# Hybrid encoder layer on eight cores: halo projections behind the first GLU chunk, and a new order of the first loads

## The edit

The K and V projections of the halo move behind the first GLU chunk of tile 0 (`HALO`), on all engines; blocks 6 and 7 of x are transposed one chunk later; ScalarE squares a block after the evictions of its step. K's weights (`load_w(0)`) are asked for when x block 1 is in, the third weights and the halo blocks of x (`load_x(4)`, `load_x(5)`) when K's weights are in, the first rope table when x block 3 is in. The stores of hT tiles 0 and 1 come later. `hcs` gets a second buffer, in the space of weight slot 9, so weight load 19 moves back with 20 and 21; the store of the last but one hc goes ahead of other loads. The last y block is scaled and stored in two halves.

```diff
...
     if j == 0:
-        return {1: [4, 5], 2: [6], 4: [7], 6: [8], 8: [9]}.get(s, [])
+        return {1: [4, 5], 3: [6], 5: [7], 6: [8], 8: [9]}.get(s, [])
     if j < NT - 1 and s in (1, 2, 3, 5):
         return [6 + 4 * j + (1, 2, 3, 5).index(s)]
     return []
+HALO = (0, 2)
...
         else:
             o.extend([("val", j, s - 2), ("glu", j, s - 2)])
+            if (j, s) == HALO:
+                o.extend([("kh", 0), ("kh", 1), ("vh",)])
             if j == 0:
                 o.append(("vgh", s - 2))
...
             if n < 10:
                 front(n)
-        if (j, s) == (0, 1):
-            o.extend([("kh", 0), ("kh", 1), ("vh",)])
     for j in range(NT):
         o.extend([(kind, j, i) for kind, i in wave1_order(j)])
...
         elif s > 1:
             o.append(("glu", j, s - 2))
+            if (j, s) == HALO:
+                o.extend([("kh", 0), ("kh", 1)])
             if j == 0:
                 o.append(("vgh", s - 2))
-        if (j, s) == (0, 1):
-            o.extend([("kh", 0), ("kh", 1)])
     for j in range(NT):
         o.extend([("cg", j, oc) for oc in range(8)])
...
         if s == 0:
             o.extend([("k", j, 0), ("k", j, 1)])
-        if (j, s) == (0, 1):
+        if (j, s) == HALO:
             o.extend([("kh", 0), ("kh", 1)])
     for t in range(64):
...
         hx = [at(f"hx{i}", Z + 49152 + 8704 * i, [128, NT, 32, 17], BF16) for i in range(2)]
         ys = at("ys", Z + 66560, [128, 32, 128], BF16)
-        hcs = at("hcs", Z + 75264, [128, 4096], BF16)
+        hcs = [at("hcs0", Z + 75264, [128, 4096], BF16), at("hcs1", RING_BASE + 9 * 8192, [128, 4096], BF16)]
         cgs = at("cgs", Z + 83456, [128, 8, 512], BF16)
...
         hx_in = [sem(f"hx_in{i}") for i in range(2)]
         cg_out = [sem(f"cg_out{i}") for i in range(2)]
-        hc_out = sem("hc_out")
+        hc_out = [sem(f"hc_out{i}") for i in range(2)]
         win_in = [sem(f"win_in{i}") for i in range(2)]
         mix_out = [sem(f"mix_out{i}") for i in range(2)]
...
                 b = rbuf(n)
                 e.wait_ge(fin_done, n + 1)
-                e.dma_start(out=y[128 * n:128 * n + 128, :], in_=r[b][:, :]).then_inc(y_out[b], 16)
+                if n < 31:
+                    e.dma_start(out=y[128 * n:128 * n + 128, :], in_=r[b][:, :]).then_inc(y_out[b], 16)
+                else:
+                    e.dma_start(out=y[128 * n:128 * n + 128, 0:1024], in_=r[b][:, 0:1024]).then_inc(y_out[b], 16)
+                    e.wait_ge(fin_done, n + 2)
+                    e.dma_start(out=y[128 * n:128 * n + 128, 1024:2048], in_=r[b][:, 1024:2048]).then_inc(y_out[b], 16)
             load_x(0)
...
             load_x(2)
             load_x(3)
+            e.wait_ge(xin_in[3], 16)
             load_cs0(0)
+            e.wait_ge(w_in_sem[0], 16)
             load_x(4)
             load_x(5)
...
                     if n >= 10:
                         load_xt(n)
-                if (j >= 1 and s == 8 or (j, s) == (0, 9)) and j + 1 < NT:
+                if j >= 1 and s == 8 and j + 1 < NT:
                     store_ht(j + 1)
                 if (j, s) == (0, 7):
                     load_cs0(1)
+                if (j, s) == (0, 9):
                     store_ht(0)
+                if (j, s) == (1, 2):
+                    store_ht(1)
                 if s == 0:
                     e.wait_ge(krope_done, krope_n[("k", j, 1)] + 1)
...
                         if c >= 2 and c < 4:
                             load_hx(c - 2)
-                if (j, s) == (0, 1):
+                if (j, s) == HALO:
                     e.wait_ge(krope_done, krope_n[("kh", 1)] + 1)
                     e.dma_start(out=kt_d[:, :, 0:128], in_=khst[:, :, 0:128]).then_inc(halo_out, 16)
...
             def store_hc(c):
                 e.wait_ge(trb_done, 4 * (c + 1))
-                e.dma_start(out=hc_d[:, :, c, :].rearrange("t p x -> p t x"), in_=hcs[:, :].rearrange("p (t x) -> p t x", t=NT)).then_inc(hc_out, 16)
+                e.dma_start(out=hc_d[:, :, c, :].rearrange("t p x -> p t x"), in_=hcs[c % 2][:, :].rearrange("p (t x) -> p t x", t=NT)).then_inc(hc_out[c % 2], 16)
             for j in range(NT):
+                if j == NT - 1:
+                    store_hc(j - 1)
                 load_ht(j + 1)
                 if j == NT - 1:
...
                     e.wait_ge(halo_out, 64)
                     load_win(0)
-                if j > 0:
+                elif j > 0:
                     store_hc(j - 1)
                 e.wait_ge(cgate_done, 8 * j + 4)
                 e.dma_start(out=cg_d[j, :, 0:4, :], in_=cgs[:, 0:4, :]).then_inc(cg_out[0], 16)
                 if j == NT - 1:
-                    e.wait_ge(hc_out, 16 * 7)
+                    e.wait_ge(hc_out[0], 64)
+                    e.wait_ge(hc_out[1], 48)
                     e.wait_ge(pe_unit, unit_value[("cg", NT - 1, 5)])
                     e.dma_start(out=hcp[:, 0:7, :], in_=hc_d[0, :, 0:7, :]).then_inc(hcp_in, 16)
                     e.wait_ge(trb_done, 4 * j + 1)
-                    e.dma_start(out=hcp[:, 7, :], in_=hcs[:, 0:512]).then_inc(hcp7_in, 16)
+                    e.dma_start(out=hcp[:, 7, :], in_=hcs[j % 2][:, 0:512]).then_inc(hcp7_in, 16)
                     store_hc(j)
                 e.wait_ge(cgate_done, 8 * j + 8)
...
                 load_hx(j + 2)
-            e.wait_ge(hc_out, 128)
+            e.wait_ge(hc_out[1], 64)
             load_win(1)
             e.wait_ge(cg_out[0], 128)
...
             store_y(31)
             for b in range(3):
-                e.wait_ge(y_out[b], 16 * len(r_users[b]))
+                e.wait_ge(y_out[b], 16 * (len(r_users[b]) + (1 if b == rbuf(31) else 0)))
         @block.gpsimd
...
             for n in range(4):
                 rms_pow(n)
-                if n == 1:
-                    e.wait_ge(xin_in[2], 16)
+                if n == 0:
+                    e.wait_ge(xin_in[1], 16)
                     load_w(0)
                 if n == 2:
                     e.wait_ge(xin_in[3], 16)
                     load_w(1)
+            e.wait_ge(w_in_sem[0], 16)
             load_w(2)
             for j, s in W0_ORDER:
...
                         load_w(RING + s)
             for j in range(NT):
-                if j < 6:
+                if j < 5:
                     e.wait_ge(pe_unit, unit_value[("cg", j, 0)])
                     load_w(14 + j)
                 if j == NT - 1:
+                    e.wait_ge(hc_out[1], 64)
+                    e.wait_ge(hcp7_in, 16)
+                    load_w(19)
                     load_w(20)
                     load_w(21)
...
                 load_tc(j + 4)
             e.wait_ge(hcp_out, 16)
-            e.wait_ge(hcp7_in, 16)
             for L in range(22, NSLOT):
                 load_w(L)
...
                     project(("val", j, s - 2), wt, 0, hT[j % 2], 0, 512)
                     project(("glu", j, s - 2), wt, 128, hT[j % 2], 0, 512)
+                    if (j, s) == HALO:
+                        e.wait_ge(ht_done, 12)
+                        for kc in range(2):
+                            project(("kh", kc), weights(0), 128 * kc, hTe, 0, 256)
+                        value_blocks(("vh",), weights(1), hTe, 0)
                     if j == 0:
                         glu_halo(s - 2, wt)
...
                     if n < 10:
                         transpose_x(n)
-                if (j, s) == (0, 1):
-                    e.wait_ge(ht_done, 12)
-                    for kc in range(2):
-                        project(("kh", kc), weights(0), 128 * kc, hTe, 0, 256)
-                    value_blocks(("vh",), weights(1), hTe, 0)
             for j in range(NT):
                 e.wait_ge(ht_in[j % 2], 16 * (j // 2 + 1))
...
                 rms_scale(n)
             for j, s in W0_ORDER:
-                for n in scaled_fronts(j, s):
-                    rms_square(n)
                 if s == 0:
                     for kc in range(2):
...
                 else:
                     half_tanh(("glu", j, s - 2), 0, 512, glu_tanh)
+                    if (j, s) == HALO:
+                        for kc in range(2):
+                            swap_halves(("kh", kc), 256)
+                        v_copy(("vh",), vhst[:, :, :])
                     if j == 0:
                         half_tanh(("vgh", s - 2), 32, 32, glu_tanh)
-                if (j, s) == (0, 1):
-                    for kc in range(2):
-                        swap_halves(("kh", kc), 256)
-                    v_copy(("vh",), vhst[:, :, :])
+                for n in scaled_fronts(j, s):
+                    rms_square(n)
                 for n in scaled_fronts(j, s):
                     rms_scale(n)
...
                 e.wait_ge(cve_done, 8 * c + 8)
-                e.wait_ge(hc_out, 16 * c)
+                if c >= 2:
+                    e.wait_ge(hc_out[c % 2], 16 * (c // 2))
+                elif c == 1:
+                    e.wait_ge(pe_unit, unit_value[slot_last_fill(9)])
```

(13 more changed lines are left out.)

## The computation

```
def mixer_layer(x, norm_g, w_in, w_dw, b_dw, ln_g, ln_b, w_pw, sink, w_out):
    h = rms_norm(x, norm_g)                       # x: rows x 2048
    z = h @ w_in                                  # to 5632 columns
    c_val, c_glu, c_gate, q, k, v, a_gate = jnp.split(z, split_points, axis=-1)
    q, k = apply_rope(q, pos), apply_rope(k, pos) # 8 heads of q, 2 of k and v
    conv_out = conformer_conv(c_val, c_glu, w_dw, b_dw, ln_g, ln_b, w_pw) * jax.nn.silu(c_gate)
    attn_out = banded_sink_attention(q, k, v, sink) * jax.nn.silu(a_gate)   # +-128 rows
    return x + jnp.concatenate([conv_out, attn_out], axis=-1) @ w_out
# conformer_conv: val * sigmoid(glu), 31 taps by channel, layer norm, silu, @ w_pw
# at the end: rms_norm(y, final_norm_g)
```

## The kernel as it stood

| | |
|---|---|
| median of 3 runs | 2070.11 us (2069.61 to 2071.58) |
| profiled execution | 2069.5 us, span of its slowest core 2067.9 us |
| spans of the 8 cores | 2056.9 to 2067.9 us |
| mean granted TensorE clock, by core | 0.992 to 0.995 |
| TensorE (PE) busy | 1998.9 us, 97% of the span |
| VectorE (DVE) busy | 1297.7 us, 63% |
| ScalarE (ACT) busy | 984.0 us, 48% |
| DMA queues, share of 16 engines | 37.9% hardware (SyncE), 10.6% software (GpSimd) |

### Profiler output for the unedited kernel

The page is one execution under the profiler, slowest core; times in us unless marked ns, Lnnn a source line. Parts: engine busy times, 40 slices in busy tenths (PEclk is TensorE's granted clock), DMA queues, the critical chain, the costliest instruction groups (busy, mean ns, idle before and its releaser), DMA issues.

```text
span 2067.9 us, 33428 instructions; the slowest of 8 cores (2056.9 to 2067.9 us)
## 1 busy us (share of the span) xinstructions
PE 1998.9 (97%) x10784; PEld 984.0 (48%) x10784; DVE 1297.7 (63%) x1870; ACT 984.0 (48%) x1856; POOL 145.0 (7%) x231
## 2 busy tenths in 40 slices
PE   5899999999999999989999999999899999999998
PEld 3554555455444555534445555554444444444443
DVE  3446556655635465468887888788665675566563
ACT  4332342234101111148998888888753444345331
POOL 1000000000141133000000000000000000000000
PEclk9999999999999999999999999999999999999999
DMA  9785654564295787641115121214654534543333
GB/s 221 181 229 176 218 187 149 177 223 169 86 207 177 210 232 208 178 152 50 49 52 148 37 88 52 88 47 109 168 187 158 182 139 159 183 155 148 147 129 136
DMA packets 80919, 309.68 MB, mean 150 GB/s; under 512 B 8176, under 2 KB 42096, under 8 KB 56688
## 3 DMA queue, kind: packets, MB, share of 16 engines
q1 hardware_dynamic: 74992, 269.79, 37.9%
q0 software_dynamic: 5760, 37.75, 10.6%
HBM read 242.63 MB, written 102.50 MB: 167 GB/s over the span
## 4 chain that ended last, share of the span: by engine, by line
PE 89%; DMA 5%; DVE 3%; issue 1%; ACT 1%; SPq 0%; DVEq 0%; POOLq 0%; ACTq 0%; POOL 0%
PE bank L898 52%; PE bank L999 21%; PE bank L986 5%; PE bank L907 3%; DMA xin<-xs 2%; PE bank L945 2%; PE bank L953 2%; PE bank L935 2%; DMA hc_d<-hcs 1%; DMA ws<-wsl 1%; PE bank L973 1%; PE bank L974 1%; DMA hx_d<-S 1%; PE bank L926 1%; PE bank L925 1%
## 5 line engine op out<-in xcount | busy, mean ns | idle before, releaser
L898 PE MATMUL bank<-hT,ws 128*128 128x512 bf16 x5376 | 1202.3, 381 | 16.1 <-DVE ag L1369 6.6
L898 PEld LDWEIGHTS bank<-hT,ws 128*128 128x128 bf16 x5376 | 524.2, 98 | 634.6 <-issue 31.4
L1104 ACT ACTIVATE th<-bank 128x512 f32<-128x512 f32 x200 | 116.0, 580 | 611.9 <-PE bank L898 578.3
L999 PE MATMUL bank<-ws,mixC 128*128 128x512 bf16 x1024 | 241.9, 379 | 0.4 <-DVE mixC L1472 0.4
L999 PE MATMUL bank<-ws,mixM 128*128 128x512 bf16 x1024 | 241.9, 379 | 0.0
L1173 ACT ACTIVATE junk<-r 128x512 bf16<-128x512 f32 x128 | 79.9, 624 | 283.9 <-DVE r L1483 256.6
L1483 DVE TENSOR_TENSOR r<-r,bank 128x512 f32<-128x512 f32 x128 | 86.9, 684 | 128.0 <-PE bank L999 127.1
L999 PEld LDWEIGHTS bank<-ws,mixC 128*128 128x128 bf16 x1024 | 100.1, 98 | 121.5 <-issue 0.9
L999 PEld LDWEIGHTS bank<-ws,mixM 128*128 128x128 bf16 x1024 | 100.2, 98 | 120.8
L1309 DVE SCALAR_TENSOR_TENSOR hst<-th,bank 128x512 bf16<-128x512 f32 x64 | 43.8, 685 | 178.7 <-ACT th L1104 178.7
L1115 ACT ACTIVATE P<-sc,nm 128x385 bf16<-128x385 f32 x256 | 154.8, 609 | 2.6 <-DVE nm L1392 1.1
(11 more groups left out here) (109 smaller groups left out, 1858.8 us busy)
## 6 DMA issues: line engine op xcount, KB each, us to landing
xin<-xs SPq DMA_DIRECT2D x32, 1024.0 KB, 8.6
ws<-wsl POOLq DMA_DIRECT2D x32, 1024.0 KB, 14.0
hT<-ht_d SPq DMA_DIRECT2D x16, 2048.0 KB, 12.4
r<-xs SPq DMA_DIRECT2D x32, 1024.0 KB, 5.3
y<-r SPq DMA_DIRECT2D x32, 1024.0 KB, 3.8
ht_d<-hT SPq DMA_DIRECT2D x8, 2048.0 KB, 6.6
xn_d<-xn SPq DMA_DIRECT2D x24, 512.0 KB, 4.5
xt<-xn_d SPq DMA_DIRECT2D x96, 128.0 KB, 4.2
```

Source lines behind the costliest of these rows:

```text
L898: ins = e.matmul(pb[:, 0:n], lhsT=w3[:, k, col:col + 128], rhs=src[:, k, t0:t0 + n], start=(k == 0), stop=(k == 15))
L999: ins = e.matmul(pb[:, :], lhsT=(mixC, mixM)[kh][j % 2][:, k, blk * 128:blk * 128 + 128], rhs=w8[:, k, :], start=(kh == 0 and k == 0), sto ...
L1104: e.activation(out=t[:, 0:n], in_=banks[bank_of[key]][:, c0:c0 + n], func=AF.Tanh, scale=0.5).then_inc(done, 1)
```

## Forecast, written ahead of the run

It took TensorE to bound the kernel, so only waits TensorE itself ends give time back: 6.1 + 3.4 + 3 - 4 + 6 + 1 = 15.5 us, so 2055 us, between 2048 and 2065, with chance 0.86 of faster.

## On the chip

The kernel now needs 0.76% less time.

The changed kernel took 2053.74 us (median of 5 runs) against 2070.11 us before: a ratio of 0.9924, 95% interval 0.9909 to 0.9938, so 16.4 us faster. The predicted time was 2055 us.

The account below looks back on a forecast made before the run.

Parts of the forecast that it names:

- The halo projections: First tile: K's halo projection waits 3.74 us for hTe, V's 2.31 us for an eviction; the move removes 6.1 us.
- slow matmuls: First tile: the two halo projections ran 5.32 and 5.18 us against about 3.5 each; some 3.4 us more gained.
- The new load order: Start: x2 and x3 share transfers with K's weights, halo x blocks come later, so K or halo transposes may wait: minus 4 us.
- The weights: First tile: two later waits for weights, 4.8 us, and a slowed chunk; hT store and halo blocks leave room: 3 of 7.5 us.
- The second projection: Two hcs buffers take the 2.4 us cgs wait, earlier hc store shortens the 7.2 us squares wait: about 6 us together.
- The 2.4 us wait for cgs: At the second projection: TensorE's wait for cgs, to be removed by the two hcs buffers, within the 6 us.
- The end: End of kernel: half of the 2.35 us final scaling overlaps its store, gaining 1 us.
- The way to a slower kernel: Start: halo blocks land some 20 us later, TensorE waits for their transposes, every weight slips: 2076 us; chance of slower 0.05.

## Afterwards

### Why the prediction was right in its sum, and where its steps were wrong

**The main cause.** The change made the kernel 16.4 us faster on the slowest core, 13.3 us on the median core of the profiled executions. Of the 13.3 us, 7.3 us came in the first tile, 5.6 us between the convolution and the scores, and 1.0 us at the very end, with 0.6 us lost between. The parts that name the change, the halo projections behind the first GLU chunk and the new order of the first loads, gained next to nothing together: with both undone the kernel took 2054.2 us against 2053.74 us, and its first tile ended at 132.7 us against 132.0 us. The gain is that of the side parts. In the first tile it is the later hT stores and the later x blocks with ScalarE's squares behind the evictions, and either suffices: with both parts as before the change the tile ended at 139.3 us, with early stores alone at 132.3 us, with early blocks and squares alone at 133.3 us (the last two with the halo place and the load order undone). Behind the convolution it is weight loads 19 to 21, held until the hc stores have landed: with the second buffer and the early store both undone and only the loads still late, the stretch from the last convolution matmul to the first score matmul stayed at 44.4 us, where it was 50.0 us before.

**The halo projections, predicted as 6.1 us of waits (for hTe, and for the eviction of V) and 3.4 us of slow matmuls.** The waits and the slow matmuls did go: the two projections take 3.66 us each and wait for nothing. But only 4.6 us of it is owed to their new place (the first tile ends at 132.7 us with the old place and 128.1 us with the new one, both with the old load order). The rest, the wait for the eviction of V and the slow matmuls behind it, is owed to the later blocks and the squares behind the evictions, as the prediction itself said of the eviction: it came back, 2.19 us and 5.32 instead of 3.66 us, when these were undone too, on top of the halo place and the load order. And what came back moved the end of the tile by 0.6 us only, since TensorE then waited less for weights; so this wait could not be counted at its full length.

**The new load order, predicted as a loss of 4 us.** Right: with the old order put back the kernel took 2050.3 us and its first tile ended 3.9 us earlier (2.4 us at the least against other profiles of the same first tile). K hardly starts earlier for having its weights asked for first (32.88 against 32.93 us), since it also waits for the last x block; and the halo blocks, asked for only when K's weights are in, make TensorE stand 4.79 us at their transposes.

**The weights, predicted as 3 us of 7.5.** About right in size: the stretch from the first GLU chunk to the end of the tile, without the halo projections, fell from 72.8 to 76.1 - 7.0 = 69.1 us, 3.7 us. The prediction gave it to the room left by the hT stores and the halo blocks. With early hT stores alone, nothing is lost (132.3 against 132.7 us), nor do the early x blocks alone cost more than 0.6 us. The prediction did not have the later x blocks among the reasons, nor that each of the two covers for the other.

**The second projection, predicted as 6 us by two hcs buffers and an earlier store.** The size was right (5.6 us, behind the convolution), the cause was wrong. One buffer, the old order of the store, and both together each left that stretch at 44.4 us, against 50.0 us before. What did it were the later weight loads, which the prediction did not mention: with weight loads before and after it, the store of 1 MB took 25.6 us (11.7 us without them), VectorE waited 15.86 us for its buffer, ScalarE 18.07 us for VectorE, and TensorE then 5.10 us for the first squares; with these loads behind the store, VectorE waited 1.95 us for the same one buffer. This is shown by elimination: with buffer and order undone, the loads are all that differs here from the kernel before. The loads alone were not put back, so whether a second buffer or the early store would have cured it with the loads left early stays open.

The 2.4 us wait for cgs, which the prediction took off for the second buffer, was not removed: 1.8 us on the slowest core. VectorE's timeline of the changed kernel shows what it hangs on:

```profile
633.95 0.69 DVE L1357 SCALAR_TENSOR_TENSOR cgs<-th,bank 128x512 bf16<-128x512 f32 x1 [12.37 <-DMA hx_d<-S]
```

It is the start of the convolution stage, where VectorE waits 12.37 us for the stores of S; hcs has no part in it.

**Where the weight loads' harm comes from.** In the 25 us around that store the weight queue moved 2.10 MB in 288 packets and took 50.3% of the engines' time, while SyncE's queue, with the store in it, moved 3.83 MB in 1318 packets and got 47.9%. The Trainium skill, page "DMA: Bandwidth & Descriptors", section "Queues, rings and completion order", says that each DMA engine takes turns between the queues that have work, one packet at a time. The near equal shares of the engines' time go with turns; the packet counts do not go with turns of one packet as this view counts them, and no run here shows what one turn holds. From the counts and shares (16 engines, 25 us), an estimate: a packet of the weight queue, 7.3 KB, held an engine for 0.70 us on average, one of SyncE's, 2.9 KB, for 0.15 us.

**The end, predicted as 1 us.** From the last output matmul to the end of the span 9.6 us became 8.6 us.

**The way to a slower kernel** (the halo blocks land late and every weight slips with them, 2076 us) existed in its first half: the wait was 4.79 us. The weights did not slip; the longest wait for them was 1.85 us on the slowest core and 2.3 us on any.

So the sum of 15.5 us met 16.4 us because the waits were read correctly from the rows and something in the change removed nearly all of them. That the sizes agree is in part luck: the halo projections were counted at 9.5 us and their place was worth 4.6, the later stores and blocks were worth 6.6 us and stood in the sum only for the 3 us of the weights and a part of those 9.5, and the second projection's 6 us came from weight loads that stood in it for nothing.

### What to carry to other kernels

A wait in the profile tells what can be won, not which edit of many wins it: when a change has several parts, undo them one by one, for one of them may be a cost (the load order here, 3.4 us of the time) and another the unnoticed cause; and where two of them cover for each other, as the late stores and the late blocks did, only undoing both shows what they are worth. Before giving a buffer its double, look at what shares the DMA engines with the store that it waits for; with the two loads beside it moved back, one buffer was as good as two. Asking for a tensor earlier helps only if it is the last thing its user waits for, and everything asked for behind it comes later.

### What was not expected of the hardware

Two loads of 1 MB on GpSimd's queue, one issued 1.2 us ahead of a 1 MB store on SyncE's queue and one 7.7 us behind it, went with a time to landing of 25.6 us for that store; with those loads held until it had landed, the same store behind the same other transfers took 11.7 us (one core each; on all eight, VectorE's wait for it was 13.1 to 15.9 us in the one case and 1.0 to 2.6 us in the other). And two causes of waiting in a chain that has slack do not add up: each alone moved the end of the first tile by 0.6 us or less, both together by 6.6 us (one profiled execution each; repeats of one first tile ended it within 1.4 us of each other).
